# Weight blocks laid out contiguously, L1 reciprocals spread over two turns, and both heads' attention scores issued together

## The edit

1. The host lays `mod_w`, `ab_w_in`, `ab_w_out`, `hy_w_in`, `hy_w_out` and `peer_wq` out in blocks, so that each partition's part of a block is one contiguous piece (16 KB, for `wq` 8 KB) where it was eight pieces of 2 KB (for `wq` 1 KB). `wq` in SBUF gets the same order.
2. ScalarE copies the two halves of the L1 sum out of PSUM; VectorE takes one half's reciprocal in each of turns 10 and 11, in SBUF, where it took both in turn 9 from PSUM. The highest frequency's row is copied first and scaled later.
3. The load of the context rows and the waits for the stored spectrum move from the first stage's end into the projection; the staging area of the spectrum moves to `ctx_cols`.
4. In the attention the scores of both heads are issued together every second item, over three banks instead of four; the context scores get two banks instead of one and a semaphore for each head.

```diff
+def column_blocks(weights, width):
+    return weights.reshape(KT, P, -1, width).transpose(2, 1, 0, 3)
...
+    for name in ("ab_w_in", "ab_w_out", "hy_w_in", "hy_w_out"):
+        arrays[name] = column_blocks(g[name][0], HALF)
+    arrays["peer_wq"] = np.stack([column_blocks(weights, 2 * P) for weights in g["peer_wq"]])
+    arrays["mod_w"] = g["mod_w"].reshape(2, P, KT, MOD_BLOCKS, HALF).transpose(0, 3, 1, 2, 4)
...
-    sp.dma_start(m.wq[:, :, half * 2 * P:(half + 1) * 2 * P],
-                 feature_major(a["peer_wq"][layer])[:, :, pair * 2 * P:(pair + 1) * 2 * P]).then_inc(m.query_weights_landed[half], 16)
+    sp.dma_start(m.wq[:, half], a["peer_wq"][layer, pair]).then_inc(m.query_weights_landed[half], 16)
...
-    weights = a["mod_w"][b // MOD_BLOCKS].rearrange("(p k) n -> p k n", k=KT)
-    return block_of(weights, b % MOD_BLOCKS)
+    return a["mod_w"][b // MOD_BLOCKS, b % MOD_BLOCKS]
...
             if n == SPECTRUM_TURN + 1:
-                dve.wait_ge(m.abs_summed, 2 * TT)
-                for half in range(2):
-                    dve.reciprocal(inv_l1[:, half * HALF:(half + 1) * HALF], m.psum[:, 6 + half, :]).then_inc(m.l1_taken, 1)
-                dve.wait_ge(m.l1_taken, 2)
                 dve.wait_ge(m.highest_ready, 2)
                 for half in range(2):
-                    cols = slice(half * HALF, (half + 1) * HALF)
-                    dve.tensor_tensor(highest[:, half, :], m.psum[32 * half:32 * half + 1, 4 + half, :], inv_l1[0:1, cols], ALU.mult).then_inc(m.highest_taken, 1)
+                    dve.tensor_copy(highest[:, half, :], m.psum[32 * half:32 * half + 1, 4 + half, :]).then_inc(m.highest_taken, 1)
+                dve.wait_ge(m.highest_taken, 2)
+            if n in (SPECTRUM_TURN + 2, SPECTRUM_TURN + 3):
+
+                half = n - SPECTRUM_TURN - 2
+                cols = slice(half * HALF, (half + 1) * HALF)
+                dve.wait_ge(m.l1_copied, half + 1)
+                m.vector.link(dve, dve.reciprocal(inv_l1[:, cols], inv_l1[:, cols]))
+                dve.tensor_tensor(highest[:, half, :], highest[:, half, :], inv_l1[0:1, cols], ALU.mult).then_inc(m.highest_scaled, 1)
...
+            act.wait_ge(m.abs_summed, 2 * TT)
+            for half in range(2):
+                act.copy(inv_l1[:, half * HALF:(half + 1) * HALF], m.psum[:, 6 + half, :]).then_inc(m.l1_copied, 1)
...
-            sp.wait_ge(m.spectrum_taken, SPECTRUM_UNITS)
-            sp.wait_ge(m.highest_taken, 2)
-            for slot in range(2):
-                sp.wait_ge(m.mod_row_stored[slot], 16 * MOD_BLOCKS // 2)
-            sp.dma_start(m.xm[:, 0:CT, :], a["ctx"][0].rearrange("(t p) d -> p t d", p=P)).then_inc(m.setup_landed, 16)
...
         def _(sp):
+            for slot in range(2):
+                sp.wait_ge(m.mod_row_stored[slot], 16 * MOD_BLOCKS // 2)
+            sp.dma_start(m.xm[:, 0:CT, :], a["ctx"][0].rearrange("(t p) d -> p t d", p=P)).then_inc(m.ctx_landed, 16)
...
-            dve.wait_ge(m.setup_landed, 16 * (TT + 3))
+            dve.wait_ge(m.setup_landed, 16 * (TT + 2))
...
         def scores(pe, i):
-            pair, t, e = items[i]
-            part = slice(e * HEAD_DIM, (e + 1) * HEAD_DIM)
-            if i >= 4:
-
-                pe.wait_ge(m.scores_biased, i - 3)
-            pe.matmul(scores_bank(i), m.q_cols[part, pair, t * P:(t + 1) * P], m.k_cols[part, pair, 0:SEQ], start=True, stop=True)
-            if i >= 1:
+
+            pair, t, _ = items[i]
+            if i >= 2:
+
+                pe.wait_ge(m.scores_biased, i - 1)
+            for e in range(2):
+                part = slice(e * HEAD_DIM, (e + 1) * HEAD_DIM)
+                pe.matmul(scores_bank(i + e), m.q_cols[part, pair, t * P:(t + 1) * P], m.k_cols[part, pair, 0:SEQ], start=True, stop=True)
+            if i >= 2:
 
                 pe.wait_ge(m.ctx_scores_taken, i)
-            pe.matmul(m.psum[:, ctx_bank, 0:CTX], m.q_cols[part, pair, t * P:(t + 1) * P], m.k_cols[part, pair, SEQ:KEYS_ALL],
-                      start=True, stop=True).then_inc(m.scores_ready, 1)
+            for e in range(2):
+                part = slice(e * HEAD_DIM, (e + 1) * HEAD_DIM)
+                pe.matmul(m.psum[:, ctx_bank[e], 0:CTX], m.q_cols[part, pair, t * P:(t + 1) * P], m.k_cols[part, pair, SEQ:KEYS_ALL],
+                          start=True, stop=True).then_inc(m.scores_ready[e], 1)
...
             for i in range(count):
                 turn_probs(pe, i)
-                if i + 4 < count:
+                if i % 2 == 0 and i + 4 < count:
                     scores(pe, i + 4)
```

More of the change, by code:

```diff
@@ L141, in wait_column_weights @@
     pe.wait_ge(m.query_weights_landed[pair % 2], 16 * (layer * (ROW_BLOCKS + PAIRS // 2) + ROW_BLOCKS + pair // 2 + 1))
-def block_of(weights, n):
-    return weights[:, :, n * HALF:(n + 1) * HALF]
 def load_block(m, sp, number, source):
@@ L161, in load_mod_row @@
     sp.dma_start(m.mod[:, cols], m.mod_saved[:, cols].to_broadcast([P, (last - first) * D])).then_inc(m.mod_row_loaded[first // 2 > 0], 16)
-def feature_major(weights):
-    return weights.rearrange("(k p) n -> p k n", p=P)
 MOD_BLOCKS = 6 * D // HALF
@@ L206, in front @@
         decay = free[:, 0:2 * D].rearrange("p (s d) -> p s d", s=2)
-        staged = free[:, 0:2 * D].rearrange("p (s n) -> p s n", s=4)
+        staged = m.ctx_cols[:].rearrange("p k n -> p (k n)").rearrange("p (s n) -> p s n", s=4)
         w3 = free[0:FFN, 2 * D:4 * D]
@@ L253, in _ @@
                     n = b - ALL_MOD_BLOCKS
-                    load_block(m, sp, PROJECT_FIRST + n, block_of(feature_major(a["ab_w_in"][0]), n))
+                    load_block(m, sp, PROJECT_FIRST + n, a["ab_w_in"][n])
                 if b - 2 < ALL_MOD_BLOCKS:
@@ L351, in filter_tensor @@
                 pe.wait_ge(m.highest_taken, 2)
-                pe.wait_ge(m.l1_taken, 2)
+                pe.wait_ge(m.l1_copied, 2)
             if n >= SPECTRUM_TURN + 1:
@@ L469, in store_spectrum @@
                 act.wait_ge(m.spectrum_stored[3], 16)
-                act.wait_ge(m.highest_taken, 2)
+                act.wait_ge(m.highest_scaled, 2)
                 for half in range(2):
@@ L496, in _ @@
                 store_spectrum(act, i)
-            for slot in range(4):
-                act.wait_ge(m.spectrum_stored[slot], 16 * SPECTRUM_UNITS // 4)
-            act.wait_ge(m.highest_stored, 32)
 def project(nc, m, a):
     blocks = 5
-    weights = feature_major(a["ab_w_in"][0])
     products = [(0, "q", f) for f in range(4)] + [(1, part, f) for f in range(4) for part in ("k", "kc")]
@@ L521, in _ @@
                 if n < blocks:
-                    load_block(m, sp, PROJECT_FIRST + n, block_of(weights, n))
+                    load_block(m, sp, PROJECT_FIRST + n, a["ab_w_in"][n])
                 else:
-                    load_block(m, sp, RESIDUAL_FIRST[0] + n - blocks, block_of(feature_major(a["ab_w_out"][0]), n - blocks))
+                    load_block(m, sp, RESIDUAL_FIRST[0] + n - blocks, a["ab_w_out"][n - blocks])
         @block.vector
         def _(dve):
-            dve.wait_ge(m.setup_landed, 16 * (TT + 3))
+            dve.wait_ge(m.setup_landed, 16 * (TT + 2))
             modulate_rows_vector(m, dve, h, TT + CT)
@@ L558, in _ @@
             for t in range(TT + CT):
+                if t == TT:
+                    for slot in range(4):
+                        act.wait_ge(m.spectrum_stored[slot], 16 * SPECTRUM_UNITS // 4)
+                    act.wait_ge(m.highest_stored, 32)
                 transpose_tile_scalar(m, act, t, t)
@@ L586, in modulate_rows_vector @@
         else:
+            if t == TT:
+                dve.wait_ge(m.ctx_landed, 16)
             rows, shift, scale = m.xm[:, t - TT, :], m.xm[:, 2, :], m.xm[:, 3, :]
@@ L638, in mix @@
         block = scope.enter_context(nc.Block(no_gpsimd_drain=True))
-        ctx_bank, turn_bank, out_bank = 4, (6, 7), 5
+        ctx_bank, turn_bank, out_bank = (3, 4), (6, 7), 5
         mixed_bank, g_turn_bank = (5, 7), 6
         def scores_bank(i):
-            return m.psum[:, i % 4, :]
+            return m.psum[:, i % 3, :]
         def turned_columns(i):
@@ L695, in bias_scores @@
                 dve.wait_ge(m.table_masked, head + 1)
-                dve.wait_ge(m.scores_ready, i + 1)
+                dve.wait_ge(m.scores_ready[e], i // 2 + 1)
                 slot = i % in_flight
@@ L769, in take_ctx @@
             def take_ctx(i):
-                act.wait_ge(m.scores_ready, i + 1)
+                act.wait_ge(m.scores_ready[i % 2], i // 2 + 1)
                 if i >= in_flight:
                     act.wait_ge(m.probs_turned, 2 * (i - in_flight + 1))
-                act.copy(logits[:, i % in_flight, SEQ:KEYS_ALL], m.psum[:, ctx_bank, 0:CTX]).then_inc(m.ctx_scores_taken, 1)
+                act.copy(logits[:, i % in_flight, SEQ:KEYS_ALL], m.psum[:, ctx_bank[i % 2], 0:CTX]).then_inc(m.ctx_scores_taken, 1)
             def exponentials(i):
@@ L805, in take_g_columns @@
```

(40 more changed lines are left out.)

## What the kernel has to compute

```python
for i in range(2):                                   # two layers, 512 rows of 1024, all float32
    mod = silu(c) @ mod_w[i] + mod_b[i]              # mod_w[i] is 1024 x 6144
    sh1, sc1, g1, sh2, sc2, g2 = split(mod, 6)
    h = x * (1 + sc1) + sh1
    if i == 0:
        y = mixer_ab(h, h_ctx, ab_w_in, ab_w_out, ...)   # 8 heads of 64, 512 + 256 keys; and a gated half
    else:
        y = hyena(h, hy_w_in, ..., hy_w_out)         # long convolution through a spectrum
    x = layer_norm(a * x + g1 * y)
    x = layer_norm(a * x + g2 * peer(x * (1 + sc2) + sh2, peer_wq[i], peer_keys[i], u[i], v[i]))

# hyena's filter: the spectrum of k2 / l1
l1 = sum(abs(fwd)) + sum(abs(bwd[1:]));  return concat([fwd, 0, reversed bwd]) / l1

# peer: q = x @ wq (1024 x 2048); the 16 best experts of each of 8 heads; per row and expert
# out += gate * gelu(x . u[expert]) * v[expert]      # 128 experts a row, 1024 + 1024 numbers each
```

## Where the time went without the edit

| what | value |
|---|---|
| median of 3 runs | 3682.54 us |
| the profiled execution's own time | 3676.32 us |
| its span | 3674.2 us |
| TensorE matmul busy | 3066.5 us (83%) |
| VectorE busy | 2215.1 us (60%) |
| ScalarE, GpSimd busy | 1037.3 us, 1305.6 us |
| moved by DMA | 1229.93 MB, of it 1073.81 MB gathered rows (147456 packets) |
| the other main queue | 150.65 MB in 86976 packets |
| issue to landing of a `wq` part (1 MB, 32 times) | 25.1 us |
| issue to landing of a `mod_w` block (2 MB, 24 times) | 14.6 and 13.9 us |
| issue to landing of an `hy_w_in` block (2 MB) | 7.9 us |
| a gather (1 MB) | 12.4 us |

### Its profile

How to read it: one execution, slowest core, us unless ns; L and a number is a source line. 1 busy time by engine, 2 the same in 40 slices (tenths; PEclk the granted TensorE clock), 3 DMA queues, 4 the chain that set the end, 5 groups by cost and what they waited for, 6 DMA issues and landing times. The chain is left out here.

```text
span 3674.2 us, 30185 instructions
## 1 busy us (share of the span) xinstructions
PE 3066.5 (83%) x7788; PEld 1328.9 (36%) x7788; DVE 2215.1 (60%) x4960; ACT 1037.3 (28%) x3105; POOL 1305.6 (36%) x1112
## 2 busy tenths in 40 slices
PE   7989899789997777787778989969998777777776
PEld 2344454344442232232224444424444222223222
DVE  4320468656666677676664343855666676677667
ACT  1011342323333333333331000223333333333332
POOL 0000222444444445455440000334444445544453
PEclk8989999999999999999998999989999999999999
DMA  9931216999999999999994112799999999999997
GB/s 328 333 126 46 79 56 240 400 396 417 416 418 422 419 395 422 422 409 422 422 421 175 46 69 69 311 392 394 416 416 421 420 403 418 422 422 412 422 422 330
DMA packets 236868, 1229.93 MB, mean 335 GB/s; under 512 B 20065, under 2 KB 53601, under 8 KB 105116
## 3 DMA queue, kind: packets, MB, share of 16 engines
q0 software_dynamic: 147456, 1073.81, 70.8%
q1 hardware_dynamic: 86976, 150.65, 11.7%
q10 hardware_dynamic: 2332, 4.22, 0.3%
HBM read 1222.28 MB, written 6.32 MB: 334 GB/s over the span
## 5 line engine op out<-in xcount | busy, mean ns | idle before, releaser
L1434 PE MATMUL psum<-weight_ring,ctx_cols 128*128 128x512 f32 x2048 | 950.2, 608 | 233.6 <-ACT ctx_cols L1311 233.6
L1178 DVE CUSTOM_DVE_ANT_0 weight_ring<-weight_ring,xm_rows 128x1024 f32<-128x1024 f32 x512 | 625.1, 1226 | 355.1 <-DMA weight_ring<-in_peer_uv,current 320.8
L1135 POOL DMA_INDIRECT weight_ring<-in_peer_uv,current x480 | 581.7, 1212 | 666.0 <-PE psum L1434 594.6
L1434 PEld LDWEIGHTS psum<-weight_ring,ctx_cols 128*128 128x128 f32 x2048 | 375.5, 192 | 771.6 <-ACT ctx_cols L1311 384.6
L1434 PE MATMUL psum<-mod_rows,ctx_cols 128*128 128x512 f32 x1024 | 503.8, 615 | 113.3 <-ACT ctx_cols L1311 113.1
L1434 PE MATMUL psum<-rows_ring,ctx_cols 128*128 128x512 f32 x1024 | 496.4, 608 | 111.2 <-ACT ctx_cols L1311 111.1
L1303 ACT ACTIVATE dots<-dots 128x2 f32<-128x2 f32 x512 | 104.2, 203 | 1709.3 <-DVE dots L1178 1709.2
L1178 DVE CUSTOM_DVE_ANT_0 rows_ring<-rows_ring,xm_rows 128x1024 f32<-128x1024 f32 x256 | 314.8, 1230 | 232.5 <-DMA rows_ring<-in_peer_uv,current 208.7
L1178 DVE CUSTOM_DVE_ANT_0 mod_rows<-mod_rows,xm_rows 128x1024 f32<-128x1024 f32 x256 | 313.7, 1225 | 229.3 <-DMA mod_rows<-in_peer_uv,current 210.6
L1135 POOL DMA_INDIRECT mod_rows<-in_peer_uv,current x240 | 286.5, 1194 | 322.6 <-PE psum L1434 285.3
L1135 POOL DMA_INDIRECT rows_ring<-in_peer_uv,current x240 | 288.0, 1200 | 318.3 <-PE psum L1434 278.8
(11 more groups left out here) (218 smaller groups left out, 2792.6 us busy)
## 6 DMA issues: line engine op xcount, KB each, us to landing
wq<-in_peer_wq SPq DMA_DIRECT2D x32, 1024.0 KB, 25.1
weight_ring<-in_mod_w SPq DMA_DIRECT2D x12, 2048.0 KB, 14.6
front_ring<-in_mod_w SPq DMA_DIRECT2D x12, 2048.0 KB, 13.9
weight_ring<-in_hy_w_in SPq DMA_DIRECT2D x6, 2048.0 KB, 7.9
weight_ring<-in_ab_w_in SPq DMA_DIRECT2D x5, 2048.0 KB, 8.0
weight_ring<-in_peer_uv,current POOLq DMA_INDIRECT x480, 12.4
spectrum_saved<-cols ACTq DMA_DIRECT2D x16, 256.0 KB, 5.7
weight_ring<-in_ab_w_out SPq DMA_DIRECT2D x2, 2048.0 KB, 8.6
```

Source lines behind the costliest of these rows:

```text
L1135: pool.indirect_dma_start(out=ring[slot], out_offset=None, in_=table, in_offset=bass.IndirectOffsetOnAxis(ap=index, axis=0)).then_inc(m.ro ...
L1178: dve.tensor_tensor_reduce(out=u, in0=u, in1=m.xm[:, t, :], scale=1.0, scalar=0.0, op0=ALU.mult, op1=ALU.add, accum_out=dots[:, n % RING:n ...
L1434: mm = pe.matmul(m.psum[:, 2 * (t % 2) + half, :], diagonal[:, slot, :], v_part[slot][:, half * HALF:(half + 1) * HALF], start=False, stop ...
```

## On the chip

The edit saved 1.6% of the run time.

The kernel after takes 3620.03 us (median of 4 runs, 3616.26 to 3625.65) where the kernel before, run beside it, took 3677.13 us (3671.45 to 3688.69): a ratio of 0.9842, with a 95% interval from 0.9811 to 0.9873. The profiled executions' spans are 3674.2 and 3619.9 us, so 54.3 us can be followed through the traces.

A forecast was written before the change was run, and what follows sets the result against it. The expert stages, most of the span, were taken to run at the gathers' rate, 421 GB/s, with TensorE three quarters busy. Gains of 25 + 9 + 7 + 5 + 16 = 62 us gave 3620 us, between 3590 and 3652.

The forecast's parts named there:

- the reload of the query weights beside the gathers: Expert stages, `wq` reload: with 8 KB pieces most of the rate deficit goes; at most 40 us, 25 us taken.
- The argument from the landing time: Expert stages: a 1 MB `wq` part lands in 25.1 us, a gather in 12.4; 8 KB pieces should land like a gather.
- The first blocks of the modulation weights: First stage, first 40 us: only 318 GB/s moved; at 421 these bytes would take 30 us; 9 us taken.
- the later blocks: First stage, from turn 10 on: TensorE is always busy, so the remaining blocks bring nothing.
- The reciprocals: First stage: two reciprocals, 6.56 us with TensorE waiting, go to turns where VectorE idles for 3 us; 7 us gain.
- The context rows: First stage: VectorE's 6.22 us wait for the context rows shrinks by 5 us, since four other tiles come first.
- The attention: Attention: both heads' scores, issued together, may run side by side, 0.7 us off an item; 0.5 us for 32 items, 16 us.
- VectorE as the next limit: Attention: VectorE then needs about 2.6 us an item and becomes the limit, so 0.5 us an item is taken.
- The way to the other side: Large weight pieces starve the ring, paired scores don't overlap: 40 us lost against 12 won, 3710 us; slower given chance 0.02.

## Afterwards

### Why the prediction was right

It forecast 3620 us from five gains of 62 us in all. The measured time is 3620.03 us, 57 us under the kernel before (47 to 69 by the interval), and the traces show 54.3 us. The largest part, 21.2 us, came from the query weights `wq` arriving in pieces of 8 KB instead of 1 KB beside the gathers; then come 19.6 us in the first stage and 13.7 us in the attention. Every gain was found where it was put, four of the five a little smaller. Two of the terms owe their size partly to luck, as told below, and that the forecast met the median to the microsecond is luck too: it was counted from 3682.54 us, and the kernel before had medians of 3677.13 and 3685.18 us in two sets of runs.

- **The main cause, the reload of the query weights beside the gathers (25 us forecast, 21.2 measured).** The two expert stages took 1418.3 and 1423.0 us before and 1407.8 and 1412.3 after; two other executions with pieces of 8 KB gave 21.3 and 24.5 us. A part of `wq` landed in 25.1 us before and in 9.2 after. With its pieces put back to 1 KB and all else kept, it landed in 25.6 us and the expert stages took 24.3 us more, so the size of the pieces is the cause and not where they lie. The argument from the landing time (as many bytes as a gather, twice the time, pieces of 1 KB against packets of 7.3 KB) held; with pieces of 2 KB the landing was 16.4 us. That a part would land like a gather was too careful: 9.2 us against 12.3. What the argument left unsaid is how the time is lost: TensorE waited about 11 us for a part once in each layer and 9 to 10 us at the row products, freed none of the eight buffers that the gathers fill meanwhile, and afterwards the rate fell to between 338 and 357 GB/s. With 2 KB pieces that waiting was 1.4 us in all, and the stages were only 3.9 us longer than with 8 KB.
- **The first blocks of the modulation weights (9 us forecast, 8.1 in the profiled execution, 3.7 at like clock).** The rate from 20 to 40 us rose from 365 to 418 GB/s, and turn 9 of the stage (one block a turn) began at 91.3 us instead of 99.4. The mechanism was right, but the size is partly luck. In the kernel before two groups of products took 13.5 us at half the clock, in the kernel after 7.7 us at the full clock. One execution with the same contiguous blocks had the half clock there as well and began turn 9 at 95.6 us, only 3.7 us earlier than before; three others began it at 89.7 to 90.8 us. The prediction had no term for the clock. That the later blocks bring nothing held to the digit: from turn 10 to the stage's last modulation row but one both kernels take 86.69 us.
- **The reciprocals (7 forecast, 6.4 measured).** The turn that had held both went from 17.77 to 11.36 us. The two turns that now hold one each stayed at 6.34 us. With the layout of the blocks changed alone, the turn stayed at 17.66 us.
- **The context rows (5 forecast, 5.1 measured).** The idle time of VectorE at the stage's end went from 6.22 to 1.16 us.
- **The attention (16 forecast, 13.7 measured).** The mechanism was right: with both heads' scores taken from the same 64 rows, so that they can't run side by side, two items took 6.40 us instead of 5.12, and the attention stage lost 16.4 us. The term was put together wrongly, though: half a microsecond for all 32 items, where the overlap had been put at 0.7 us an item. In truth 22 items gained 0.73 us each, 16.0 us together, and the other ten lost 2.1 us, so that the sum came near by two errors that nearly cancel. The first four have no weighted products to do yet; TensorE waited up to 1.9 us there for VectorE's copy of the probabilities, where it had waited up to 0.4. The last four have no scores left to issue. A part of the first items' loss is also the clock: from 409 to 423 us it was granted at 0.76 on average, and a pair of score products there took 2.08 us instead of 1.13.
- **VectorE as the next limit.** It was to need 2.6 us an item and to stop the gain there. The item takes 2.56 us, but TensorE's own row of work (transposes, scores, context scores, weighted products) fills the two items' 5.12 us without a gap, and VectorE is busy for 4.87 us of them. So TensorE, and not VectorE, sets the pace, by a small margin; this step came out near without being quite right.

The way to the other side did not come. Large weight pieces did not hold the gathers back: over the 450 us with the reload the two stages moved 419 and 417 GB/s, 408 and 407 before. And the paired scores did overlap.

### What to carry to other kernels

A small transfer beside a saturated stream is judged by the number of its pieces: the landing times of 25.6, 16.4 and 9.2 us for pieces of 1, 2 and 8 KB fit a wait of each piece for about one packet of the other queue. Making the pieces 2 KB instead of 1 KB gave five sixths of the gain (20.5 of 24.3 us in the two expert stages). A likely reason is that it brought the landing time under what the ring could bridge, by an estimate 20 us (eight gathers of 1 MB at 420 GB/s), but no run changed the ring. A landing time that is long for its bytes, followed by a dip in the rate, is the sign to look for. When two products use different halves of the array's rows, issue them next to each other: 4 records then took the time of 2. A saving per item must be multiplied by the items in the steady part only; here 22 of 32. Before a difference of a few microseconds is given to a change, compare how long one and the same product took in both traces, and where that differs, look at the granted clock.

### What the runs showed of the hardware that was not expected

- The granted clock at the start of the attention differs between executions of nearly the same program, after a stretch in which TensorE had much idle time (1.56 of 7 us busy from 381 to 388 us in the kernel after). At 0.50 the two score records of a product took 2.07 us instead of 1.12. The half clock was over by 402 us in the kernel after, with two windows at 0.76 later. With the layout changed alone it came back at 411 us and held past 439 us, and the attention took 11.5 us longer than before with the same code. A difference of 10 us between two profiled executions can be that alone, in a stage as in the whole span.
- The first stage shows the same. After waits for its first blocks TensorE ran two groups of products in 13.5 us at half clock in the kernel before and in 7.7 us at full clock in the kernel after, and five executions with the same contiguous blocks differ by 6.0 us in the start of turn 9 (89.67 to 95.64 us).
- A reciprocal of 128x512 float32 took 3.34 us on VectorE, nearly five times an addition or a copy of that size (0.69 us); read from PSUM it took nearly the same (6.56 us for two).
